# Decoder block on eight cores: stores moved to ScalarE and GpSimd, scalings swapped between engines, opening and merge reordered

## The diff under test

- The y stores are issued by GpSimd at a group's last chunk, and the late gates' stores by ScalarE; SyncE issued both.
- The scaling of x by the decay to the chunk's end (x_dt_end, the state's operand) moves from eight ScalarE instructions to one of VectorE, at the end of the item before. The SSD norm weight moves from one GpSimd instruction to four of ScalarE, ahead of the square.
- A new weight tile takes the one of four buffers whose last reader comes first, not the next in turn.
- The opening's list is reordered; four buffers hold z_attn gates for the store, not two; the first weight load waits for the first x, and three others are issued one step later.
- The merge's last step comes three positions after its first, not two, with two buffers for its operand.
- The first branch projection over YT waits for each group of YT when it comes to it.

The diff with little of its context:

```diff
         self.zat = carve(88864, [128, 1024], F32)
-        self.zst = [carve(95072 + i * 2048, [128, 4, 256], BF16) for i in range(2)]
+        self.zst = [carve(95072 + i * 2048, [128, 4, 256], BF16) for i in range(4)]
...
         self.mrg = carve(56368, [128, 2, 128], F32)
-        self.ogm = carve(57392, [128, 2, 128], BF16)
+        self.ogm = [carve(57392, [128, 2, 128], BF16), self.ones_f[:, :].bitcast(BF16).rearrange("p (h c) -> p h c", h=2)]
...
-    seq = [("xq", 0), ("xq", 1), ("xs", 0), ("xt", 0)]
-    for i in range(1, 4):
-        seq += [("xs", i), ("xq", i + 1), ("xt", i), ("zb", i - 1)]
-    seq += [("xs", 4), ("xq", 5), ("xt", 4), ("zb", 3), ("xs", 5), ("xq", 6), ("xt", 5), ("zb", 4), ("ze", ("za", 0, 0)),
-            ("xs", 6), ("xq", 7), ("xt", 6), ("zb", 5), ("xs", 7), ("xt", 7), ("zb", 6), ("zb", 7), ("tables",)]
+    seq = [("xq", 0), ("xq", 1), ("xs", 0), ("xt", 0), ("xq", 2), ("xs", 1), ("xt", 1)]
+    for i in range(2, 7):
+        seq += [("zb", i - 2), ("xq", i + 1), ("xs", i), ("xt", i)]
+        if i == 5:
+            seq.append(("ze", ("za", 0, 0)))
+    seq += [("zb", 5), ("xs", 7), ("xt", 7), ("zb", 6), ("zb", 7)]
     for n in range(1, 8):
-        seq += ([("slot", za[n])] if n > 1 else []) + work[n] + [("ze", za[n])]
+        seq += ([("slot", za[n])] if n > 1 else []) + work[n] + [("ze", za[n])] + ([("tables",)] if n == 1 else [])
...
     out = []
-    if 0 <= t - 2 < 8:
-        out.append(("merge2", hb, t - 2))
+    if 0 <= t - 3 < 8:
+        out.append(("merge2", hb, t - 3))
...
                 load = ("onload", 8 * hb - 8)
-            if hb > 1 and g == 2 and i < 2:
+            if hb > 1 and g == 2 and i < 3:
...
         nblk += 1
-        if n < 2:
+        if n < 3:
...
             seq.append(("onload", 24))
-        elif 10 <= k < 20:
+        elif 10 <= k < 21:
...
             else:
-                SP.wait_ge(*ev.at("ZA", 3, 1))
-                SP.wait_ge(*ev.at("ZA", 3, 0))
+                for n in range(4, 8):
+                    SP.wait_ge(*ev.at("ZA", *ZAS[n][1:]))
...
     on_next = 0
-    def y_store(g):
-        SP.wait_ge(*ev.at("y", g * 8 + 7))
-        SP.dma_start(out=m.YGT[g * 512:(g + 1) * 512, :].rearrange("(f p) t -> p f t", p=128),
-                     in_=m.xact[g % 2]).then_inc(*ev.sig("y_stored%d" % (g % 2), "YGT", g, by=16))
-
         SP.dma_start(out=m.yt_group(g), in_=m.YGT[g * 512:(g + 1) * 512, :].rearrange("(f p) t -> p f t", p=128),
-                     ).then_inc(*ev.sig("yt_front_landed" if g < 4 else "yt_back_landed", "YT", g, by=16))
+                     ).then_inc(*ev.sig("yt_landed%d" % min(g, 4), "YT", g, by=16))
...
             SP.wait_ge(*ev.at("za", hb, hf))
-            SP.dma_start(out=m.ZAd[hb, :, 4 * hf:4 * hf + 4, :], in_=m.zst[hf]).then_inc(*ev.sig("za_stored%d" % hf, "ZA", hb, hf, by=16))
+            n = ZAS.index(e[1]) % 4
+            SP.dma_start(out=m.ZAd[hb, :, 4 * hf:4 * hf + 4, :], in_=m.zst[n]).then_inc(*ev.sig("za_stored%d" % n, "ZA", hb, hf, by=16))
...
                 csrow(1)
-            if q >= 1 and q % 8 == 0 and q < 56:
-                y_store(q // 8 - 1)
                 SP.dma_start(out=m.AT7, in_=m.ATd[896:1024, :]).then_inc(*ev.sig("at_back_landed", "AT", 1, by=16))
-        elif e[0] == "slot" and e[1][0] == "gate":
-            j = e[1][1]
-            SP.wait_ge(*ev.at("gate", j))
-            SP.dma_start(out=m.Gd[j * 128:(j + 1) * 128, :], in_=m.gst).then_inc(*ev.sig("gate_stored", "Gd", j, by=16))
...
         PE.wait_ge(*ev.at("wbf", i))
-        return m.W4[i % 4]
+        return m.W4[WBUF[i]]
...
             for h in range(2):
-                ins = PE.transpose(out=bank(mb).bitcast(BF16)[:, h * 128:(h + 1) * 128], in_=m.ogm[:, h, :], identity=m.ident)
+                ins = PE.transpose(out=bank(mb).bitcast(BF16)[:, h * 128:(h + 1) * 128], in_=m.ogm[MERGES.index((hb, t)) % 2][:, h, :], identity=m.ident)
...
     ssd_back(0, 4, 1, front, first=True)
-    PE.wait_ge(*ev.at("YT", 3))
-    ssd_front(0, 4, (False, False))
+    wb = tile(("sa", 0))
+    for ct in range(2):
+        for kc in range(16):
+            if ct == 0 and kc % 4 == 0:
+                PE.wait_ge(*ev.at("YT", kc // 4))
+            for tt in range(2):
+                ins = PE.matmul(out=bank(4 + 2 * ct + tt), lhsT=wb[:, kc, ct * 128:(ct + 1) * 128], rhs=ysrc(kc, tt), start=False, stop=False)
+        ins.then_inc(*ev.sig("projected", "proj", "sa", 0, ct))
...
     def square(q):
+        g, c = q // 8, q % 8
+        A.wait_ge(*ev.at("y gated", q))
+        for pr in range(4):
+            ins = A.activation(out=m.xact[g % 2][:, pr, c * 128:(c + 1) * 128], in_=m.t2[q % 3][:, pr, :], func=AF.Copy, scale=m.hns[:, 4 * g + pr:4 * g + pr + 1])
+        ins.then_inc(*ev.sig("y_done", "y", q))
...
         ins.then_inc(*ev.sig("x_skip", "skip", q))
-
-    def x_dt_end(q):
-        g, c = q // 8, q % 8
-        A.wait_ge(*ev.at("tm", ("x", g, 3)))
-        A.wait_ge(*ev.at("wendT"))
-        if q >= 2:
-            A.wait_ge(*ev.at(*(("ST", q - 2) if (q - 2) % 8 < 7 else ("ST", q - 3))))
-        for j in range(8):
-            ins = A.activation(out=m.xdtd[q % 2][:, j * 64:(j + 1) * 64], in_=m.xs_tm[g % 2][:, c, j * 64:(j + 1) * 64], func=AF.Copy,
-                               scale=m.wendT[1][:, c, g * 8 + j:g * 8 + j + 1])
-        ins.then_inc(*ev.sig("x_dt_end", "xdtd", q))
...
             if (hb, t) == (0, 0):
+                A.wait_ge(*ev.at("ZA", 3, 0))
...
                 A.activation(out=m.gst, in_=m.cacc[k], func=AF.Copy, scale=0.5, bias=0.5).then_inc(*ev.sig("gate_done", "gate", j))
+                A.wait_ge(*ev.at("gate", j))
+                A.dma_start(out=m.Gd[j * 128:(j + 1) * 128, :], in_=m.gst).then_inc(*ev.sig("gate_stored", "Gd", j, by=16))
...
                 x_skip(e[1])
-            q = e[1] + 1
-            if 0 <= q < 64:
-                g, c = q // 8, q % 8
-                if c < 7:
-                    x_dt_end(q)
...
     V.tensor_scalar(out=m.half[:, :], in0=cst[:, C_GB:C_DSK], scalar1=0.5, scalar2=None, op0=ALU.mult).then_inc(*ev.sig("halved", "half"))
-    V.memset(m.ones_f[:, :], 1.0)
...
                         in1=nwT.unsqueeze(2).to_broadcast([128, KC, 128]), op=ALU.mult).then_inc(*ev.sig("x_normed", "xnT", i))
+
+    def x_dt_end(q):
+        g, c = q // 8, q % 8
+        V.wait_ge(*ev.at("tm", ("x", g, 3)))
+        V.wait_ge(*ev.at("wendT"))
+        if q >= 2:
+            V.wait_ge(*ev.at(*(("ST", q - 2) if (q - 2) % 8 < 7 else ("ST", q - 3))))
+        V.tensor_tensor(out=m.xdtd[q % 2].rearrange("p (j f) -> p j f", j=8), in0=m.xs_tm[g % 2][:, c, :].rearrange("p (j f) -> p j f", j=8),
+                        in1=m.wendT[1][:, c, g * 8:g * 8 + 8].unsqueeze(2).to_broadcast([128, 8, 64]), op=ALU.mult).then_inc(*ev.sig("x_dt_end", "xdtd", q))
...
             V.wait_ge(*ev.at("za tanh", e[1]))
-            if n >= 2:
-                V.wait_ge(*ev.at("ZA", *ZAS[n - 2][1:]))
-            V.scalar_tensor_tensor(out=m.zst[hf].rearrange("p b c -> p (b c)"), in0=m.zat, scalar=1.0, in1=bank(BK[e[1]], 2),
+            if n >= 4:
+                V.wait_ge(*ev.at("ZA", *ZAS[n - 4][1:]))
+            V.scalar_tensor_tensor(out=m.zst[n % 4].rearrange("p b c -> p (b c)"), in0=m.zat, scalar=1.0, in1=bank(BK[e[1]], 2),
...
             if g >= 2:
-                V.wait_ge(*ev.at("y", (g - 1) * 8 - 1))
+                V.wait_ge(*ev.at("y gated", (g - 1) * 8 - 1))
...
                 V.wait_ge(*ev.at("AT mm", 3, 7))
+                V.memset(m.ones_f[:, :], 1.0)
...
                 V.tensor_tensor(out=m.MT[q % 2], in0=m.csrow[q % 2], in1=m.CBs[c // 4][:, c % 4, :].unsqueeze(1).to_broadcast([128, 8, 128]), op=ALU.mult).then_inc(*ev.sig("m_done", "MT", q))
+        elif e[0] == "item" and e[1] == -1:
+            x_dt_end(0)
...
             V.tensor_tensor(out=m.t1, in0=bank(6).rearrange("p (r t) -> p r t", r=4), in1=m.Erow[q % 2], op=ALU.mult).then_inc(*ev.sig("y_state_scaled", "t1", q))
+            if q < 63 and c != 6:
+                x_dt_end(q + 1)
...
         if i >= 4:
-            P.wait_ge(*ev.at(*WLASTUSE[i - 4]))
-        P.dma_start(out=m.W4[i % 4][:, 0:WT[i][3], 0:WCOLS[i]], in_=wt_src(m, i)).then_inc(*ev.sig("tile_landed%d" % (i % 4), "wbf", i, by=16))
+            P.wait_ge(*ev.at(*WLASTUSE[WPREV[i]]))
+        P.dma_start(out=m.W4[WBUF[i]][:, 0:WT[i][3], 0:WCOLS[i]], in_=wt_src(m, i)).then_inc(*ev.sig("tile_landed%d" % WBUF[i], "wbf", i, by=16))
...
         nonlocal w_next
-        while w_next < len(WT) and WLAST.get(w_next - 4, len(SEQ)) <= n:
+        while w_next < len(WT) and WLAST.get(WPREV[w_next], len(SEQ)) <= n:
+    P.wait_ge(*ev.at("xin", 0))
...
             P.tensor_tensor(out=rs, in0=rs, in1=m.stat[:, 66:67], op=ALU.pow).then_inc(*ev.sig("x_rs", "x rs", i))
-            if i in (5, 6, 7):
-                w_dma(i - 4)
+            if i in (6, 7, 8):
+                w_dma(i - 5)
...
             P.wait_ge(*ev.at("zs", hb))
-            if k:
```

(20 more changed lines are left out.)

## The computation

```python
xn = rms_norm(x, norm_w);  proj = xn @ w_in       # q k v, z_attn, z_ssd, xbc, dt, gates
# branch A: rotary on q and k, three dilated window attentions per head slot,
# merged by their softmax denominators
y_attn = (attn * silu(z_attn)) @ w_attn_br
# branch B: xbc = silu(conv(xbc)); scan over chunks of 128 tokens (L), 8 groups (G) of 8 heads (J)
y_diag = einsum("bcgls,bcgjls,bcsgjp->bclgjp", cb, decay_in, xs * dt)
state  = state * chunk_decay + einsum("bclgn,bcgjl,bclgjp->bcgjpn", bm, decay_to_end, xs * dt)
y_off  = einsum("bclgn,bcgjpn,bcgjl->bclgjp", cm, prev_state, exp(cs))
ssd = rms_norm((y_diag + y_off + xs * d_skip) * silu(z_ssd), ssd_norm_w)
y_ssd = ssd @ w_ssd_br
g = sigmoid(gate_logits + gate_b)
h = x + (g[0] * y_attn + g[1] * y_ssd) @ w_out;  out = rms_norm(h, final_norm_w)
```

## The kernel as it stood

| | |
|---|---|
| median of 3 runs | 2658.38 us |
| the profiled execution, its own time | 2661.21 us |
| its span, slowest core (8 cores: 2624.6 to 2660.1) | 2660.1 us |
| PE / DVE / ACT / POOL busy | 2465.3 / 1513.2 / 1231.1 / 858.3 us |
| granted TensorE clock, core 3 (the slowest) | 0.970 |
| DMA: GpSimd's queue / the other | 34.8% / 20.9% of 16 engines' span |

### Its profile

One profiled execution on the slowest core, in us unless ns is written; L12 is line 12 of the kernel. 1 busy time (PEld: TensorE's weight loads), 2 busy tenths in 40 slices (PEclk: granted clock), 3 DMA queues, 4 the chain that ended last, 5 costly groups with the idle time before them and its releaser, 6 DMA issues.

```text
span 2660.1 us, 43882 instructions; the slowest of 8 cores (2624.6 to 2660.1 us)
## 1 busy us (share of the span) xinstructions
PE 2465.3 (93%) x14668; PEld 1324.3 (50%) x14668; DVE 1513.2 (57%) x1731; ACT 1231.1 (46%) x2685; POOL 858.3 (32%) x768
## 2 busy tenths in 40 slices
PE   4899999999999999999999998989999988899998
PEld 4655666556656644444444443444444434344443
DVE  3365465675675645876648686877868753111123
ACT  5432333333333355643447786877868767000001
POOL 1110000000000000110016787978769777233320
PEclk9899999999999999999999998999999989999999
DMA  8833434444444454544455767576566777765564
GB/s 212 206 61 53 81 73 89 97 86 89 97 86 84 102 113 98 111 88 80 69 102 111 143 111 144 121 152 126 122 148 118 155 127 182 184 140 114 112 172 142
DMA packets 141706, 312.76 MB, mean 118 GB/s; under 512 B 24368, under 2 KB 83760, under 8 KB 121392
## 3 DMA queue, kind: packets, MB, share of 16 engines
q0 software_dynamic: 25744, 155.46, 34.8%
q1 hardware_dynamic: 115744, 154.50, 20.9%
HBM read 420.27 MB, written 40.57 MB: 173 GB/s over the span
## 4 chain that ended last, share of the span: by engine, by line
PE 52%; DVE 12%; DMA 10%; POOL 9%; issue 8%; ACT 7%; SPq 1%; DVEq 1%; ACTq 0%; POOLq 0%
PE ps L837 31%; PE ps L868 9%; DVE arena L1654 4%; PE ps L1098 4%; PE ps L1159 4%; DMA arena<-csd 4%; DMA Gd<-arena 2%; POOL arena L1861 2%; ACT arena L1407 2%; DMA arena<-x 1%; POOL arena L1873 1%; POOL arena L1801 1%; POOL xnT L1875 1%; POOL arena L1870 1%; PE ps L995 1%
## 5 line engine op out<-in xcount | busy, mean ns | idle before, releaser
L837 PE MATMUL ps<-xnT,wbf 128*128 128x512 bf16 x7168 | 1624.8, 386 | 33.7 <-DMA wbf<-wt 16.2
L837 PEld LDWEIGHTS ps<-xnT,wbf 128*128 128x128 bf16 x7168 | 703.1, 99 | 881.6 <-issue 101.7
L1794 POOL DMA_DIRECT2D wbf<-wt x145 | 82.6, 570 | 749.3 <-PE ps L837 458.8
L868 PE MATMUL ps<-wbf,xnT 128*128 128x256 bf16 x2752 | 313.3, 276 | 10.9 <-DVE arena L1630 10.6
L868 PEld LDWEIGHTS ps<-wbf,xnT 128*128 128x128 bf16 x2752 | 291.4, 121 | 27.0 <-issue 12.5
L1654 DVE SCALAR_TENSOR_TENSOR arena<-arena,half 128x1024 f32<-128x1024 f32 x144 | 270.2, 1876 | 50.5 <-ACT arena L1352 39.4
L1189 ACT ACTIVATE arena<-arena 128x256 bf16<-128x256 f32 (+1 forms) x192 | 89.7, 468 | 261.1 <-DVE arena L1568 260.9
L1715 DVE TENSOR_TENSOR arena<-arena 128x1024 bf16<-128x1024 f32 x64 | 117.7, 1839 | 130.9 <-ACT arena L1407 127.6
L1861 POOL TENSOR_TENSOR arena<-arena,cst_s 128x1024 f32<-128x1024 f32 x64 | 163.0, 2548 | 65.6 <-DMA arena<-csd 65.5
L1407 ACT ACTIVATE arena<-arena 128x128 f32<-128x128 f32 x512 | 156.9, 393 | 21.7 <-POOL arena L1861 21.5
L1654 DVE SCALAR_TENSOR_TENSOR arena<-arena,cst_s 128x1024 f32<-128x1024 f32 x120 | 154.2, 1285 | 19.6 <-ACT arena L1352 10.7
(11 more groups left out here) (183 smaller groups left out, 2834.4 us busy)
## 6 DMA issues: line engine op xcount, KB each, us to landing
wbf<-wt POOLq DMA_DIRECT2D x136, 1024.0 KB, 9.6
arena<-csd SPq DMA_DIRECT2D x64, 512.0 KB, 5.9
arena<-x SPq DMA_DIRECT2D x16, 1024.0 KB, 8.3
arena<-ecd SPq DMA_DIRECT2D x128, 128.0 KB, 6.6
arena<-Og SPq DMA_DIRECT2D x32, 390.0 KB, 3.9
Og<-arena SPq DMA_DIRECT2D x64, 130.0 KB, 2.8
Gd<-arena SPq DMA_DIRECT2D x32, 256.0 KB, 6.0
arena<-Gd SPq DMA_DIRECT2D x32, 256.0 KB, 4.5
```

What stands on the lines that cost most here:

```text
L837: ins = PE.matmul(out=bank(b0 + tt), lhsT=wb[:, kc, ct * 128:(ct + 1) * 128], rhs=rhs(koff + kc, tt), start=(first and kc == 0), stop=(las ...
L868: ins = PE.matmul(out=oap, lhsT=m.xnT[:, kc, t0:t0 + d * 127 + 1:d], rhs=wb[:, kc, 0:256], start=(kc == 0), stop=(kc == KC - 1))
```

## Timing with the edit

Slower: a run takes 0.62% more time than it did.

The changed kernel is slower. Ratio of its time to the time before: 1.0062, 95% interval 1.0044 to 1.0079; four runs took 2670.60 to 2676.18 us, those of before 2655.54 to 2659.66. (Two more of its six runs fell in the chip's slower state, with one die or both at a lower granted clock; all comparisons leave such runs out.)

A forecast was written before the change was run, and what follows sets the result against it. TensorE, busy for 93% of the span, was taken as the bound. Shortened waits summed to 20 + 25 + 6 + 5 + 8 = 64 us; five sixths, 53 us, were counted: 2605 us, 8 in 10 between 2572 and 2640.

The forecast's parts named there:

- Weight buffers by last reader: 6 of 16.2 us: Choosing each weight tile's buffer by earliest last reader was to take 6 us of TensorE's 16.2 us of waits for weights.
- 25 of 43.3 us in the SSD stage: SSD stage: of TensorE's waits for the cast state (29.0 us) and the decayed x (14.3 us), 25 us were to go.
- VectorE gains some 40 us of work: SSD stage: VectorE takes over the scaling of x, gains some 40 us and is about 75% busy there.
- The merge, 20 us: Merge transposes wait 25.8 us for GpSimd's gate multiply; one step more between them and a second buffer take away 20 us.
- The opening, 8 us: Opening: four gate buffers shorten the 10.6 us wait for the gate multiply and waits of transposes behind it, about 8 us.
- the branch projection, 5 us: First branch projection over YT, split by YT group, was to save 5 of 8.1 us of waiting.
- The strongest way to the other side: GpSimd waits at group ends for ScalarE's late y; six waits passed to TensorE cost 84 us: 2678 us. Slower: 0.06.

## Review

### Why the prediction was wrong

The changed kernel takes 1.0062 of the time before (1.0044 to 1.0079), where 53 us less had been forecast, 2605 us. The main cause is the new table of weight buffers. The first weight tile, ("za", 0), has no entry in the list of last readers, so its buffer is taken as held until the branch projections, and the kernel has three weight buffers in place of four for all that comes between. The same table put alone into the kernel before made it slower, 1.0140 (1.0115 to 1.0165), about 37 us, and TensorE's waits for weights rose there from 16.2 to 61.9 us on one core. The changed kernel with the one entry added took 0.9913 (0.9888 to 0.9938) of the time before; with its buffers in turn (each tile in the buffer of the tile four ahead of it, as in the kernel before) it took 0.9901.

The steps of the prediction:

- *"Weight buffers by last reader: 6 of 16.2 us"* is the step that failed. It priced what the new rule is meant to do and not what its table holds: in place of a gain of 6 us it cost about 40. The tiles' transfers were as fast as before (median 9.7 us to landing on core 4) but asked for one freed buffer later. From medians of the cores' stages, with this table against buffers in turn: 26 us lost in the SSD chunks, 8 in the opening, 5 around the branch projections, 39 in all. The 8 in the opening come only with its reordered list; put alone into the kernel before, the table made the opening 3.5 us shorter and the chunks 36 us longer. In attention and history three buffers cost nothing that can be told (1213.2 against 1212.2 us). With the entry repaired, the rule itself gained nothing measurable.
- *25 of 43.3 us in the SSD stage*, from the cast state, the decayed x and the row loads no longer queued behind stores: none of it came. With buffers in turn the chunks took 841.0 us against 836.5 before, and 832.6 with the two scalings put back; then with the stores put back too, 832.0. The work moved as forecast (on core 4 GpSimd's busy time fell from 859.8 to 761.5 us and ScalarE's from 1228.2 to 1207.7), but TensorE's waits moved with it. The chain of waits had shown a transfer of 24.66 us ahead of GpSimd's mask, and the masks did wait less (GpSimd's waits for the rows fell from 52.4 to 33.7 us on core 4). The queue behind the stores accounts for little of that transfer's length: with the stores moved, buffers in turn and the scalings back, the longest such transfer still took 24.0 us on core 3 (24.7 before) and 20.7 on core 4 (23.1 before). And TensorE then waited elsewhere: with buffers in turn the waits for the cast state fell from 17.8 to 5.5 us on core 4, and those for the decayed x rose from 18.1 to 49.5. That the chain runs through one of several loops of nearly the same length would explain this; no run shows it directly.
- *VectorE gains some 40 us of work*: the size was right in all, 48.9 us on core 4 (busy time 1510.7 to 1559.6 us), though the moved instructions themselves took 66.3 us (56 of 1.19 us on average), because some stood behind GpSimd. What the step left out is that TensorE now waits longer for them: 36.5 us where it waited 18.1 for ScalarE's, on core 4.
- *The merge, 20 us*: the mechanism was right. The transposes' wait for GpSimd went (29.0 us on core 4), but the scores' wait for VectorE beside it rose from 6.4 to 20.8 us, so attention and history came out 11 us shorter (1224.1 to 1213.2). No run undid the merge alone, so whether it brought on that second wait stays open.
- *The opening, 8 us, and the branch projection, 5 us*: more than that with four weight buffers, 12 us (175.8 to 163.4) and 10 us (409.0 to 399.1). In the opening that is partly luck: the wait for the gate multiply, from which the term was priced, fell only from 12.2 to 7.5 us on core 4, and the wait for the scaled x, which the term had not priced, from 33.9 to 27.9. In the branch projection the wait for YT, 6.0 us on core 4, was gone, as forecast.
- *The strongest way to the other side*, 84 us lost to GpSimd waiting for a y that ScalarE finishes one item later: the waits were there, 58.5 us in 6 on core 4, the longest 15.2, but they were not the main cause; with buffers in turn and both scalings put back, so that GpSimd waits for its own y, the chunks were only 8 us shorter. The loss came by a way that wasn't named.

Without the table, the rest of the change gave 26 us (0.9901), half of the 53.

### What to carry to other kernels

When a change replaces a fixed rotation of buffers by a computed one, print how many tiles each buffer gets and where each load comes in the program before pricing it: a tile without a last reader keeps its buffer, and nothing stops or gives a wrong result. Price a term of the sum by the stage in which it acts (here by the start of the same matmul in both kernels), and take waits in a loop of several engines as one budget: a wait removed there mostly comes back under another releaser. A transfer in the chain is no evidence of its own; here, moving the stores that stood in its queue was worth nothing (chunks of 832.6 us with them moved, 832.0 with them back).

### What the runs showed of the hardware

A VectorE instruction can stand for as long as a GpSimd instruction runs. Of the 56 scalings of the decayed x on core 4 of the changed kernel, the 37 that began while no GpSimd tensor instruction ran took 0.68 us each, and the 19 that began inside one took 1.20 to 3.73 us; four of these, which began right behind a y store of GpSimd, took 3.72 or 3.73. GpSimd, and then the VectorE instruction (start, us, what):

```profile
1859.10 2.36 POOL L1864 TENSOR_TENSOR arena<-arena,cst_s 128x1024 f32<-128x1024 f32 x1
1861.41 1.27 POOL L1873 TENSOR_TENSOR arena<-arena 128x512 f32<-128x512 f32 x1
1862.88 1.37 POOL L1876 TENSOR_TENSOR arena<-arena,xnT 128x512 f32<-128x512 f32 x1 [0.20 <-POOL arena L1873]
```

```profile
1859.52 3.72 DVE L1448 TENSOR_TENSOR arena<-arena 128x512 bf16<-128x512 bf16 x1
```

It began 0.42 us into the first GpSimd instruction and ended at 1863.24, 0.56 us after the second had ended: it stood through two of them. The Trainium skill, GPSIMD Engine Reference, section 8 (Key points), says that GpSimd shares its SBUF interfaces with VectorE, with contention from VectorE instructions that have two SBUF inputs; this one has two, and the trace agrees. Moving this work from ScalarE to VectorE beside a busy GpSimd thus cost more in these instructions than the time of one alone says: 66.3 us for 56 of them, where 56 times 0.68 is 38.
